# Two-layer encoder trunk: conv taps in other places, head norms, fans and scores at other points of the key and value stages, x turned by parts

### What is the reference?

```python
def swiglu(x, w_gate, w_up, w_down):                     # d_ff 2816
    return (silu(x @ w_gate) * (x @ w_up)) @ w_down

def even_mixer(h, w_in, b_f, conv_w, conv_b, conv_norm, q_norm, k_norm, w_out):
    u, g, q, k, v, f_logit = split(h @ w_in)             # 512 columns each, f_logit 8
    a = causal_depthwise_conv(u * sigmoid(g), conv_w) + conv_b   # 31 taps
    a = silu(rmsnorm(a, conv_norm))
    q, k = rmsnorm(q, q_norm), rmsnorm(k, k_norm)        # by head, 8 heads of 64
    log_f = log_sigmoid(f_logit + b_f)
    o = forgetting_attention(q, k, v, log_f)             # causal softmax(q k / 8 + cum_i - cum_j) v
    return concatenate([a, o]) @ w_out

for layer in range(2):
    x = x + 0.5 * swiglu(rmsnorm(x, ffn1_norm), ...)
    x = x + mixer(rmsnorm(x, mix_norm), ...)             # layer 0: even_mixer; layer 1: 3 taps, gated
    x = x + 0.5 * swiglu(rmsnorm(x, ffn2_norm), ...)
```

### Which lines change?

The waits of TensorE for the mask copy move from the key stage to the first scores. The head norms of the key stage are made one block sooner, and fans 0 to 3 come behind the last two key blocks instead of behind the last and in the value stage. The scores of the first two pairs stand earlier in the value stage, and the third scores behind the first transposition. The conv taps are spread otherwise. In the opening the high parts are made straight from the transposed banks, copies and squares of the last blocks come behind the weight split, and 12 small matmuls whose result nobody reads are added. The diff is cut to its core.

```diff
+    SQUARES_AT = 5
+    WARM, WARM_BLOCK = (2, 2, 6, 2), 2
-    TURN_BANKS = (4, 5, 1, 2, 3)
+    TURN_BANKS = (1, 2, 3, 4, 5)
-    TAPS_A, TAPS_QK = [0, 4, 3, 4, 4, 4, 4, 4], [2, 2, 4, 2, 4, 2, 4, 2]
-    TAPS_V, TAPS_T = [2, 1], 1
-    ACT_TAPS_A, ACT_TAPS_QK, ACT_TAPS_V = [3, 3, 4, 3], [3, 4, 4, 4, 4, 3, 4, 4], [4, 5, 5, 5]
-    ACT_TAPS_T = {t: 1 for t in range(1, 5)}
+    TAPS_A, TAPS_NEXT, TAPS_QK = [0, 4, 3, 4, 4, 4, 4, 4], 1, [3, 4, 5, 0, 2, 3, 1, 1]
+    TAPS_V, TAPS_T = [1, 2, 2, 2], 1
+    ACT_TAPS_A, ACT_TAPS_NEXT, ACT_TAPS_QK, ACT_TAPS_V = [3, 4, 4, 3], 5, [4, 3, 4, 4, 3, 4, 3, 3], [3, 3, 4, 3, 2]
+    ACT_TAPS_T = {t: 1 for t in range(2, 6)}
-    CUM_AT = 6
-    V_SUMS, V_FANS = (0, 0), [(0, 2), (1, 0), (2, 0), (2, 1), (2, 2), (2, 3)]
-    V_SCORES = [(3, 1), (3, 2)]
+    CUM_AT = 5
+    QK_FANS, V_SUMS, V_FANS = {6: 0, 7: 2}, (0, 0), [(1, 2), (1, 3), (2, 0), (2, 1)]
+    V_SCORES = [(2, 3), (3, 2)]
...
 # ScalarE, pair: the first tap of an A_GATE group ahead of the sigmoid
+                        if ph is A_GATE and not first and u == 2:
+                            conv_taps(1)
 # ScalarE, attention
                     if t == 1:
+                        act.wait_ge(col_ready, 1)
+                        value(0)
+                        conv_taps(ACT_TAPS_V[4])
                         value(2)
 # ScalarE, opening
-            new_x(0, 0, 0)
+            for j in (0, 1):
+                first_high(j)
+            first_square(0)
             split_hi(phases[0], 0, 0)
-            new_x(1, 1, 0)
-            with act.Fori(1, KD // 2) as g:
-                for half in range(2):
-                    new_x(g * 2 + half, half, 0)
+            for j in (2, 3):
+                first_high(j)
+            for j in range(4, KD):
+                first_square(j - 3)
+                first_high(j)
             split_hi(phases[0], 0, 1)
+            for j in (KD - 3, KD - 2, KD - 1):
+                first_square(j)
 # ScalarE, key stage
+                    act.preload_act_table_set(LOG_EXP)
+                    conv_taps(ACT_TAPS_NEXT)
                     for i in range(ph.units):
-                        if i == AB + 2:
-                            head_hi(1)
                         split_hi(ph, i // 4, i % 4 + 2)
+                        if i == AB + 1:
+                            head_hi(1)
...
-                        if i == AB + 1:
+                        if i == AB:
                             head_root(1)
+                        if i == AB + 2:
+                            act.wait_ge(qgain_ready, 2)
+                            qk_high(0)
+                            qk_high(1)
                         conv_taps(ACT_TAPS_QK[i])
 # VectorE, opening
             dve.wait_ge(first_ready, 1)
+            for j in (0, 1):
+                first_low(j)
+                first_copy(j)
+            split_lo(phases[0], 0, 0)
+            for j in range(2, KD):
+                first_low(j)
+                if 3 <= j < KD - 1:
+                    first_copy(j - 1)
             split_lo(phases[0], 0, 1)
+            for j in (KD - 2, KD - 1):
+                first_copy(j)
 # VectorE, key stage
+                    conv_taps(TAPS_NEXT)
                     for i in range(ph.units):
+                        if i in QK_FANS:
+                            qk_scale(QK_FANS[i])
+                            qk_scale(QK_FANS[i] + 1)
                         split_lo(ph, i // 4, i % 4 + 2)
-                        if i == AB + 2:
-                            head_lo(1)
...
+                        if i == AB:
+                            head_mean(1)
                         if i == AB + 1:
-                            head_mean(1)
+                            head_lo(1)
+                        if i == AB + 2:
+                            qk_low(0)
+                            qk_low(1)
 # TensorE
+            def warm(n):
+                for _ in range(n):
+                    pe.matmul(bank[6][:, 0:P], ones[:, :], ident[:, :], start=True, stop=True)
             pe.wait_ge(consts_ready, 3)
+            warm(WARM[0])
             pe.wait_ge(first_arrived, 16)
             pe.transpose(bank[7][:, 0:FIRST], ...)
+            warm(WARM[1])
 # in turn_x(j), behind the waits for its bank
+                if j == WARM_BLOCK:
+                    warm(WARM[2])
 # in turn_in(0), behind the first four blocks
+                    warm(WARM[3])
                     pe.wait_ge(wlo_ready, 1)
 # scores(0), and the key stage
+                    pe.wait_ge(identr_ready, 2)
-                    pe.wait_ge(identr_ready, 2)
                     for i in range(ph.units):
-                        if i == QK - 1:
-                            fan(0)
-                            fan(1)
+                        if i in QK_FANS:
+                            fan(QK_FANS[i])
+                            fan(QK_FANS[i] + 1)
 # TensorE, attention
-                    if len(V_SCORES) <= t < PAIRS:
+                    if len(V_SCORES) < t < PAIRS:
                         scores(t)
...
                         turn(t - TURN_AT)
+                    if t == len(V_SCORES):
+                        scores(t)
```

More of the change, by code:

```diff
@@ L239, in trunk @@
     DVE_TILES, ACT_TILES = [0, 2], [1, 3]
-    TAPS_A, TAPS_QK = [0, 4, 3, 4, 4, 4, 4, 4], [2, 2, 4, 2, 4, 2, 4, 2]
-    assert sum(TAPS_A) + sum(TAPS_QK[:2]) == TAPS
-    TAPS_V, TAPS_T = [2, 1], 1
-    ACT_TAPS_A, ACT_TAPS_QK, ACT_TAPS_V = [3, 3, 4, 3], [3, 4, 4, 4, 4, 3, 4, 4], [4, 5, 5, 5]
-    ACT_TAPS_T = {t: 1 for t in range(1, 5)}
-    assert sum(ACT_TAPS_A + ACT_TAPS_QK + ACT_TAPS_V) == TAPS * len(ACT_TILES)
+    TAPS_A, TAPS_NEXT, TAPS_QK = [0, 4, 3, 4, 4, 4, 4, 4], 1, [3, 4, 5, 0, 2, 3, 1, 1]
+    assert sum(TAPS_A) + TAPS_NEXT + TAPS_QK[0] == TAPS
+    TAPS_V, TAPS_T = [1, 2, 2, 2], 1
+    ACT_TAPS_A, ACT_TAPS_NEXT, ACT_TAPS_QK, ACT_TAPS_V = [3, 4, 4, 3], 5, [4, 3, 4, 4, 3, 4, 3, 3], [3, 3, 4, 3, 2]
+    ACT_TAPS_T = {t: 1 for t in range(2, 6)}
+    assert sum(ACT_TAPS_A + ACT_TAPS_QK + ACT_TAPS_V) + ACT_TAPS_NEXT == TAPS * len(ACT_TILES)
     EARLY = sum(ACT_TAPS_A) - sum(ACT_TAPS_A) // TAPS - 1
@@ L596, in _ @@
                 if ph is A_GATE:
-                    for n in range(QK):
-                        add_taps(ACT_TAPS_QK[n])
+                    add_taps(ACT_TAPS_NEXT + sum(ACT_TAPS_QK))
                 if ph is VP:
@@ L659, in new_x, with first_high, first_square @@
                 act.activation(sq[:, half:half + 1, :], x[:, one, :], ACT.Square).then_inc(sq_ready, 1)
+            def first_high(j):
+                act.wait_ge(x_turned, j + 1)
+                act.activation(xg_hi[:, j, :], bank[TURN_BANKS[j % len(TURN_BANKS)]][:, :], ACT.Copy,
+                               scale=vec[:, j + GAIN_COL[0]:j + GAIN_COL[0] + 1]).then_inc(xhi_ready, 1)
+            def first_square(j):
+                act.wait_ge(x_new, j + 1)
+                if j >= 2:
+                    act.wait_ge(sq_added, j - 1)
+                act.activation(sq[:, j % 2, :], x[:, j, :], ACT.Square).then_inc(sq_ready, 1)
             logs = [0]
@@ L710, in group @@
                         if ph is A_GATE and not first:
-                            conv_taps(ACT_TAPS_A[u])
+                            conv_taps(ACT_TAPS_A[u] - (1 if u == 1 else 0))
                         if u % 2 == 1 and ph.gate == "silu":
@@ L882, in _ @@
                     act.activation(qk_gain[:, 1:2], vec[:, V_Q + 1:V_Q + 2], ACT.Copy).then_inc(qgain_ready, 1)
+                    act.preload_act_table_set(LOG_EXP)
+                    conv_taps(ACT_TAPS_NEXT)
                     for i in range(ph.units):
-                        if i == AB + 2:
+                        split_hi(ph, i // 4, i % 4 + 2)
+                        if i == AB + 1:
                             head_hi(1)
-                        split_hi(ph, i // 4, i % 4 + 2)
                         act.wait_ge(unit_done, ph.unit0 + i + 1)
@@ L892, in _ @@
                         if i == 1:
-                            act.preload_act_table_set(LOG_EXP)
                             act.wait_ge(lf_abs, 1)
@@ L905, in _ @@
                             act.activation(cum_r[:, :], cum[:, :], ACT.Copy).then_inc(cumhi_ready, 1)
-                        if i == AB + 1:
+                        if i == AB:
                             head_root(1)
+                        if i == AB + 2:
+                            act.wait_ge(qgain_ready, 2)
+                            qk_high(0)
+                            qk_high(1)
                         conv_taps(ACT_TAPS_QK[i])
                 elif ph.kind == "v":
-                    act.wait_ge(qgain_ready, 2)
+                    qk_high(2)
+                    qk_high(3)
+                    conv_taps(1)
                     head_root(2)
-                    qk_high(0)
-                    qk_high(1)
+                    conv_taps(ACT_TAPS_V[0] - 1)
                     split_hi(ph, 0, 2)
                     head_hi(2)
```

(48 more changed lines are left out.)

### What does the profiler show before the change?

One profiled execution on the slowest core, in us unless ns is written; L12 is line 12 of the kernel. 1 busy time (PEld: TensorE's weight loads), 2 busy tenths in 40 slices (PEclk: granted clock), 3 DMA queues, 4 the chain that ended last, 5 costly groups with the idle time before them and its releaser, 6 DMA issues.

```text
span 1865.5 us, 22324 instructions
## 1 busy us (share of the span) xinstructions
PE 1839.6 (99%) x8277; PEld 1507.3 (81%) x8277; DVE 829.8 (44%) x942; ACT 638.8 (34%) x841; POOL 353.8 (19%) x295
## 2 busy tenths in 40 slices
PE   8999999999989999999999999999999999999999
PEld 6888888887668888888888888888888888888887
DVE  5434343366975433433334343333455443434321
ACT  5333322246775333332233333322212343333221
POOL 4111111126873111111011111110113221111000
PEclk9999999999999999999999999999999999999999
DMA  5333343232103333343323333332333333333331
GB/s 158 94 101 92 99 119 98 76 81 78 46 15 102 102 98 98 93 117 95 103 72 98 95 96 101 115 93 86 89 94 98 99 93 100 91 101 100 113 111 37
DMA packets 341404, 174.85 MB, mean 94 GB/s; under 512 B 6305, under 2 KB 340333, under 8 KB 341357
## 3 DMA queue, kind: packets, MB, share of 16 engines
q1 hardware_dynamic: 337100, 172.12, 31.9%
q10 hardware_dynamic: 4256, 2.11, 0.4%
HBM read 172.10 MB, written 2.10 MB: 93 GB/s over the span
## 4 chain that ended last, share of the span: by engine, by line
PE 93%; DVE 3%; ACT 2%; issue 1%; POOL 1%; DMA 0%; SPq 0%; ACTq 0%; POOLq 0%; DVEq 0%
PE bank L1320 30%; PE bank L1322 30%; PE bank L1321 30%; DVE conv L996 1%; DVE w_lo L960 1%; POOL conv L514 0%; ACT tap_prod L791 0%; PE bank L1527 0%; ACT w_hi L647 0%; DMA x_rows<-in_x 0%; DVE neg_max L1183 0%; PE bank L1543 0%; ACT probs_a L848 0%; PE bank L1457 0%; PE bank L1500 0%
## 5 line engine op out<-in xcount | busy, mean ns | idle before, releaser
L960 DVE TENSOR_TENSOR w_lo<-raw,w_hi 128x1024 fp32r<-128x1024 f32 (+2 forms) x308 | 406.5, 1320 | 712.8 <-ACT w_hi L647 712.4
L1320 PE MATMUL bank<-xg_hi,w_hi 128*128 128x512 f32 x1728 | 675.5, 391 | 7.8 <-DVE w_lo L960 4.4
L1322 PE MATMUL bank<-xg_hi,w_lo 128*128 128x512 f32 x1728 | 673.3, 390 | 0.0
L1321 PE MATMUL bank<-xg_lo,w_hi 128*128 128x512 f32 x1728 | 673.2, 390 | 0.0
L647 ACT ACTIVATE w_hi<-raw 128x1024 fp32r<-128x1024 f32 (+2 forms) x308 | 340.2, 1104 | 783.0 <-PE bank L1322 782.7
L1320 PEld LDWEIGHTS bank<-xg_hi,w_hi 128*128 128x128 f32 x1728 | 325.0, 188 | 79.0 <-issue 6.9
L1321 PEld LDWEIGHTS bank<-xg_lo,w_hi 128*128 128x128 f32 x1728 | 325.1, 188 | 67.5 <-issue 0.5
L1322 PEld LDWEIGHTS bank<-xg_hi,w_lo 128*128 128x128 f32 x1728 | 324.9, 188 | 67.6
L546 POOL TENSOR_TENSOR scaled<-acted,rstd 128x512 f32<-128x512 f32 x92 | 118.6, 1289 | 845.1 <-ACT acted L709 797.2
L1320 PE MATMUL bank<-h_hi,w_hi 128*128 128x512 f32 x704 | 274.5, 390 | 0.0
L1322 PE MATMUL bank<-h_hi,w_lo 128*128 128x512 f32 x704 | 274.0, 389 | 0.0
(11 more groups left out here) (197 smaller groups left out, 1014.8 us busy)
## 6 DMA issues: line engine op xcount, KB each, us to landing
raw<-in_ffn_w_gate SPq DMA_DIRECT2D x88, 512.0 KB, 3.8
raw<-in_ffn_w_up SPq DMA_DIRECT2D x88, 512.0 KB, 3.8
raw<-in_ffn_w_down SPq DMA_DIRECT2D x64, 704.0 KB, 4.5
raw<-in_od_w_in SPq DMA_DIRECT2D x24, 512.0 KB, 3.8
raw<-in_ev_w_in SPq DMA_DIRECT2D x20, 512.0 KB, 3.8
raw<-in_ev_w_out SPq DMA_DIRECT2D x16, 256.0 KB, 2.8
raw<-in_od_w_out SPq DMA_DIRECT2D x8, 512.0 KB, 3.7
x_rows<-in_x SPq DMA_DIRECT2D x4, 512.0 KB, 6.7
```

Source lines behind the costliest of these rows:

```text
L960: dve.tensor_tensor(w_lo[:, u % 2, c0:c0 + n], raw[:, u % 4, 0:n], raws(w_hi[:, u % 2, c0:c0 + n]), ALU.subtract).then_inc(wlo_ready, 1)
L1320: pe.matmul(dst, a[0], b[0], start=start, stop=False)
L1321: pe.matmul(dst, a[0], b[1], start=False, stop=False)
L1322: return pe.matmul(dst, a[1], b[0], start=False, stop=stop)
```

### How long did it take before?

| | |
|---|---|
| time, median of 3 | 1867.89 us (1866.55 to 1870.07) |
| profiled execution: time, span | 1867.27 us, 1865.5 us |
| TensorE busy | 1839.6 us (99%), 8277 matmuls |
| VectorE busy | 829.8 us (44%) |
| ScalarE busy | 638.8 us (34%) |
| GpSimd busy | 353.8 us (19%) |
| share of the chain that ended last | PE 93%, DVE 3%, ACT 2% |

### What happened to the run time?

Run time stayed within half a per cent, down by 0.27%.

| | before | changed kernel |
|---|---|---|
| time, median | 1868.95 us (11 runs, lowest 1866.55) | 1864.24 us (11 runs, 1861.45 to 1865.62) |
| ratio | | 0.9973, 95% interval 0.9964 to 0.9982 |
| profiled execution: time, span | 1867.27 us, 1865.5 us | 1865.23 us, 1863.4 us |
| TensorE busy | 1839.6 us | 1842.7 us |

The change is worth 4.7 us, not 12. Two of the 11 runs of the kernel before took 2191.6 and 2654.7 us and do not enter the ratio. A ratio given with its interval is an estimate from the runs and not the quotient of the two medians; in this document the two differ by up to 0.0006. Four runs of the changed kernel took 1861.5 to 1861.7 us at a mean granted clock of 0.998, six took 1864.2 to 1865.6 us at 0.994 or 0.995, and one lay between. The profile is of one of the six.

A forecast was written before the change was run, and what follows sets the result against it. The prediction took TensorE to bound the kernel, busy for 1839.6 us of the 1865.5 us span. Its four terms, 4 + 2.5 + 3.5 + 2 = 12 us, led from 1867.9 to 1856 us, between 1850 and 1862.

The forecast's parts named there:

- The key stage's start: Key stage: TensorE's 2.8 us idle for a mask copy and 1.7 us lost to the lower clock; 4 us taken.
- The first head norms and a late weight split: Head norms: first fan waits 1.7 us for rows, one weight split comes 1.4 us late; 2.5 us taken.
- The opening: Opening: matmuls at 0.63 us instead of 0.39, second weight tile 1.6 us late, against six added matmuls; 2 us taken.
- The value stage: Value stage: third scores wait 4.1 us for a value copy, then the clock loses 1.7 us; 3.5 of 5.8 us taken.
- slower case: Earlier fans and scores wait for norms no sooner, clock drops, warming matmuls delay x: 1872 us; chance 0.03 for slower.

### Why was the prediction wrong?

The forecast was 1856 us, 12 us faster, with a range of 1850 to 1862. Measured were 1864.24 us, 4.7 us faster (ratio 0.9973, interval 0.9964 to 0.9982). The direction was right, and three of the four terms were near what the runs showed. The fourth had the wrong sign.

**The key stage's start, taken as 4 us: right.** The forecast took back an idle stretch and the lower clock behind it. TensorE idled for 2.8 us for a mask copy that only the scores need. With that wait alone moved, the kernel before became 4.4 us faster.

**The first head norms and a late weight split, taken as 2.5 us: near.** From the start of the key stage to its last sums the trace became 6.8 us shorter. With the mask's wait alone moved, the same stretch became 3.8 us shorter (56.0 to 52.2 us), which leaves 3.0 us for the norms and the split. The wait at the first fan (the small matmul that spreads the norms of the heads over the partitions) shrank only from 1.7 to 1.1 us; the split's wait of 1.4 us went, and with the shorter wait at the fans the clock stayed up.

**The opening, taken as 2 us: nearly right.** The traces show 1.7 us at the start of the key stage, and 1.2 us of it is the small added matmuls: without them that stage starts that much later. With them the first products took 0.40 us instead of 0.63, which are this kernel's durations at the full and at the lower clock; the granted clock of the rows reads 1.00 there in both traces, so the durations are the only sign of it.

**The value stage, taken as 3.5 us of gain: this step failed.** From the last sums of the head norms to the end of the conv norm's squares the time grew from 70.9 to 77.3 us, a loss of 6.4 us. The forecast priced the wait that the stage had (4.1 us for a value copy, gone indeed) and put at nothing the fans of the second half of the heads, which the change also moves forward. The head norms are made a block sooner only for the first half of the heads. For the second half the change asks sooner and delivers later. The first fan that needs their rows comes two value slots earlier (a slot is six matmuls, 1.4 us), while on VectorE the mean moved behind a weight split, a product for the forget gates, a tap and another low part, and the low rows behind two taps and a split. From the end of the sums to the rows it took 13.6 us instead of 8.3, and TensorE idled for 5.3 us from 485.4 us on. Behind that wait, in the profiled run, the clock stood at 0.50 (1.2 GHz) until about 508 us.

The main cause of the missing gain is therefore the order of VectorE's and ScalarE's work behind the second head sums. With only that order changed, mean, inversion and low rows ahead of splits and taps, the kernel took 1855.95 us, 8.3 us less than the changed kernel and 12.9 us less than the kernel before; the wait was gone. With the rows as late as ever but the wait filled by matmuls that nobody reads, it took 1861.37 us. So of the 8.3 us some 2.9 are the clock's and 5.4 the late rows' own. The clock's share is an average over unlike runs: filling the wait gains 3.6 us on the runs of the changed kernel at a mean clock of 0.994 to 0.995 (median 1865.0 us) and 0.1 us on those at 0.998 (1861.5 us). Half clock over 17 us of work should cost about 8 us, but much of it is hidden. With the wait filled TensorE is 7.5 us ahead at the first scores (500.1 against 507.6 us), 5.4 us ahead at the second, since it waits 2.2 us there for a value copy, and 3.9 us ahead at the first transposition, since the clock falls behind that wait; 3.9 us is what is left at the end.

That an idle stretch is followed by the lower clock agrees with the Trainium skill, page "TensorE: Matmul & The Clock Gate", section "What's actually happening": the throttled state is the default, and activity releases it. How long the clock stays down behind the same 5.3 us wait is open. It came back 17 us after the wait in the profiled run of the changed kernel, 5.4 us after it with the later three of the four fans moved apart from the first, and 4 us after it in a run of the changed kernel without its small opening matmuls, where the order of the fans is that of the changed kernel.

The forecast did name this way of failing, as its slower case (earlier fans waiting for norms that come no sooner). It gave the case 3% and 1872 us, as if all terms had to fail together. One term failing was far likelier than that. Had the value stage only brought nothing, the other three terms taken would have given 1859.4 us, inside the range; it was the sign of this one that led out of it. What was missing was to follow one chain: in the kernel before it took 8.3 us from the sums to the rows, and the new place of the fan leaves 8.4 us. There was no slack even with the old order, so each operation put ahead of the rows on VectorE becomes a wait.

The fans' new places are not what costs the time. With the last four fans and the first two scores put back and the rows as late as ever, the kernel took 1867.5 us (1862.3 to 1870.2), no better than the changed kernel at either end of its runs, since the wait moved to a weight split. The gain of the value stage itself stayed small even in the best order (70.9 to 69.5 us, 1.4 us against 3.5 taken), since waits of 2.1 us for a value copy and 1.1 us for a scaled tile come in. How the value stage of the kernel before would do behind the new key stage was not tried.

### What carries over to other kernels?

Where a change makes a consumer ask earlier, follow its producer's whole chain through every engine's order, and compare chain length with the new distance; do it for each half of the work, since "sooner" may hold for one only. On an engine nearly always busy, put the short operations of a chain that TensorE waits for ahead of fillers such as taps, and ahead of splits that are needed later. A wait on a whole stage for something that only a later stage reads is a cheap gain to look for: here one moved line gave 4.4 us.

### What did the runs show of the hardware?

The same wait of 5.3 us was followed by about 17 us of the lower clock in one trace and by 4 us in another with the same order of matmuls behind it, TensorE busy in both; with fewer fans close behind the wait it was 5.4 us. Of the 22 runs with the fans close together (the changed kernel, with and without its small opening matmuls) 13 had a mean granted clock of 0.994 or 0.995; of the ten with the fans apart none was below 0.996. So the matmuls of four rows, one behind each six full ones, may make the long stretch possible, but they do not bring it about by themselves, and what decides it is not known.

The length of an idle stretch did not decide either whether the clock fell behind it. It fell behind idle stretches of 1.7 and 2.8 us in the kernel before and of 2.2 us in the kernel with the wait filled, and it stayed up behind 3.3 us in the traced run of the kernel with the fans at their old places.

In the runs of the changed kernel the mean granted clock went from 0.994 to 0.998 with no change of program, which is about 20 and 7 us at half clock (an estimate: twice the missing share, times 1863 us), and the time from 1865.0 to 1861.5 us, medians of the two groups. With the wait filled all four runs lay within 0.6 us. Twenty-four matmuls of 128 x 128 x 128 in fp32 took 5.5 us at the full clock and just filled the idle time that was there.
